# Token-block scaling and turning of x, k-outermost HGRN values over eight PSUM banks, and another order for modulation rows and weight remainders

## The chip, the cores and the metric

The kernel runs on all 8 cores of one Trainium2 chip. Each core computes the output of its own 128 tokens and reads the whole sequence; the cores don't exchange anything. The metric is the device time in microseconds (us) of the slowest core. Engines are named as in the profile: PE is TensorE (PEld its weight loads), DVE is VectorE, ACT is ScalarE, POOL is GpSimd, SP is SyncE, which here only issues DMAs.

## What is computed

One encoder layer over 1024 tokens of width 1024, cut to what matters here:

```python
mod = silu(c) @ w_ada + b_ada                    # six rows of 1024: shift1, scale1, gate1, shift2, scale2, gate2
h = rmsnorm(x, norm1_w) * (1 + scale1) + shift1
p = h @ w_in                                     # split into the inputs of three mixers and their gates
# neighbourhood attention, gated linear attention (GLA), HGRN2:
#   HGRN2: forget = lb + (1 - lb) * sigmoid(f), key = (1 - lb) * sigmoid(-f), value = i, both directions
x = x + gate1 * (merged @ w_out)
h = rmsnorm(x, norm2_w) * (1 + scale2) + shift2
x = x + gate2 * ((silu(h @ w_ffn_gate) * (h @ w_ffn_up)) @ w_ffn_down)
return rmsnorm(x, final_norm_w)
```

## The kernel before

**Split products.** Every large product is made of three: an fp32 operand is held as a high part (`HI`, `HS[:, k]`: ACT's copy into the format fp32r) and a low part (`LO`, `HS[:, 8 + k]`: the operand less its high part). `split_product` (L570) issues high x high, low x high and high x low for each k of eight. So a weight block needs a load into one of four 1 MB ring slots (`RAW`), ACT's `high_part` (L849) and then `low_part` (L514), the remainder, by DVE for the columns up to `low_split(p)` and by POOL for the others. For pieces 1 to 17 `low_split` is 0: POOL does all of it; for piece 0 DVE does.

**Pieces.** The work is a list of pieces, one weight block each, cut into units, one PSUM bank each. Pieces 0 and 1 are the two 256-column halves of the HGRN values (8 token blocks each), 2 to 5 the forget inputs of the four HGRN heads (`P_F`, units fa, fb, fb of 512 tokens), 6 the low-rank input (`P_LR`), 7 and 9 the GLA keys (`P_GK0`, `P_GK1`), 8 and 10 the GLA values (`P_GV0`, `P_GV1`), 11 and 12 the HGRN queries, 13 the GLA query, then neighbourhood attention (14 to 19), gates, projections, output and the feed-forward part. Each engine walks through the same list in its own queue: PE computes a unit into one of three banks, ACT evacuates it (`evacuate`), and DVE does the elementwise work of the piece.

**Keys.** For F piece h DVE runs `hgrn_keys(h)` (L1264): its first part after the first two evacuations, its tail after the third. The result is turned by PE in the next piece after its second unit (`KD_AT`), and the states are made after its third (`ST_AT`). Units of fb are evacuated into a single buffer, so ACT waits for the turn of the keys of the head before. `hgrn_logs` stands at piece 6, `gla_keys` at pieces 8 and 10, `own_sums` at 11. At piece 11 PE turns the gate columns of `MOD` and waits for all modulation rows; q is turned in piece 14 (`QT_AT`).

**Modulation.** Of the 48 modulation columns, 16 are needed for the first norm (e = 0 to 7, one of shift1 and one of scale1 each). They come from 1 MB loads: for three of them (`ADA_PE`) PE multiplies 16 blocks by a column, for the others DVE (`ada_rows`, L1179) makes two sums of products over 1024 and adds the bias. Rows e = 8 to 23 serve the rest of the layer; DVE does 8 to 15 before the first F piece, and then one e a piece.

**The front.** x comes turned (`xt`, feature by token, two loads). ACT squares each k, PE sums the squares with a matrix of ones into `PG`, ACT makes the reciprocal root for all tokens on all partitions (Ln, Exp), and DVE and POOL multiply four k each by it. Then ACT applies scale and shift, copies the high part, and POOL or DVE makes the low part. The values' k loop is inside the token block.

**The planner.** `STREAM` is the order of all loads in the single SP queue, which is strictly in order. For each load the module-level code picks the ring slot that comes free first, and sets `SPLIT_AT[p]`, the step at which ACT makes the high part of piece p: some pieces ahead, but not before the slot is free (`_from`). `LOW_AT[p]` is one step later, at most p. In each engine's loop all due parts come at the head of the step, DVE's modulation rows ahead of them, its key work behind.

Of the kernel before, what the change touches and what calls it, by code (L numbers as in the profile page):

```python
# [59 lines left out]
P_HGV = [piece("v", [("v", n) for n in range(8)], half=i, br=0) for i in range(2)]  # L60
# [53 lines left out]
_last, _loads = {}, [0] * RAWS  # L114


SPLIT_AT, ADA_AT = [], {}
_free, _from = [(-1, k) for k in range(RING)], 0
_free += [(JOINS[(k - RING) // 2][1] + 1, k) for k in range(RING, RAWS)]
for _e in STREAM:  # L120
    _free = [f for f in _free if _e[0] != "w" or _e[1] <= UNTIL.get(f[1], NP)]
# [7 lines left out]
    if _e[0] == "w":  # L129

        _ahead = 1 if _e[1] in (2, 3) else 2 if _e[1] < P_HQ[0] else 4 if _e[1] in P_OUT else 3
        SPLIT_AT.append(max(_e[1] - _ahead, _from))
        _free.append((_e[1] + 1, _k))
    else:
        _from += _e[1] >= 16
        ADA_AT[_e[1]] = _from
        _free.append((_from, _k))


def low_split(p):  # L140

    if p == 0:
        return COLS
# [6 lines left out]
NTH_DVE = [sum(SLOT[("w", q)] == SLOT[("w", n)] and low_split(q) > 0 for q in range(n + 1)) for n in range(NP)]  # L150
NTH_POOL = [sum(SLOT[("w", q)] == SLOT[("w", n)] and low_split(q) < COLS for q in range(n + 1)) for n in range(NP)]
# [3 lines left out]
PG_USES = (["rs"] + [f"st{c}" for c in range(6)] + ["base"] + [f"lv{l}" for l in range(NL)]  # L155
# [54 lines left out]
def build(nc, cvec, prm, cst, xt, xo, stream, lup, bias, nfin, nwb, out):  # L210
    ctx = ExitStack()
    with ctx:
        sem = lambda name: ctx.enter_context(nc.semaphore(name))
        raw_ld = [sem(f"raw_ld{k}") for k in range(RAWS)]
        w_dve = [sem(f"w_dve{k}") for k in range(RAWS)]
        w_pool = [sem(f"w_pool{k}") for k in range(RAWS)]
# [154 lines left out]
        SQ = [SQ0, at("SQ1", vo_at, [P, T])]  # L371
# [11 lines left out]
        CS = sb("CS", [P, KD])  # L383
# [37 lines left out]
        bank = lambda p, u: BANK[ring_no(p, u) % NBANK]  # L421
        ROWS = [slice(0, 64), slice(64, P)]
# [1272 lines left out]
```

## Time and profile before

The median of three runs is 701.36 us (686.86, 705.88 and 701.36).

| | core 1, the slowest |
|---|---|
| profiled execution | 704.7 us of span (cores: 677.5 to 704.7) |
| PE busy | 619.9 us, 88%, 3810 matmuls |
| DVE busy | 434.2 us, 62% |
| ACT busy | 339.8 us, 48% |
| POOL busy | 282.2 us, 40% |
| mean granted PE clock | 0.854 |
| chain that ended last | PE 63%, DVE 17%, ACT 7%, DMA 6%, issue 5%, POOL 1% |
| moved by DMA | 119.16 MB, 169 GB/s on average |

The profiled execution has no time of its own beside its span. The span runs from the first to the last instruction. Busy times overlap, as the engines work side by side. The granted clock is the share of its full rate of 2.4 GHz that PE was given; 0.50 is 1.2 GHz. The chain that ended last follows each wait back to what released it.

### The profile page before, as it was taken

What the parts mean: (1) busy time and instruction counts of PE and PEld (TensorE: products, weight loads), DVE (VectorE), ACT (ScalarE), POOL (GpSimd) and SP (SyncE); (2) the same over time, 40 slices, a digit from 0 to 9 for tenths busy, and PEclk for the clock granted to TensorE, in tenths of its full rate; (3) what the DMA queues carried; (4) which work ended last, traced back from release to release, by engine and by line L of the source; (5) the groups of instructions that cost most, each with busy time, mean ns of one, the idle gap of its engine ahead of it and who ended that gap; (6) DMA issues with size and microseconds to landing.
All of it is one profiled execution on the core that took longest, in us unless ns stands there. A gap on an engine that the chain in (4) does not pass through costs nothing.

```text
span 704.7 us, 9794 instructions; the slowest of 8 cores (677.5 to 704.7 us)
## 1 busy us (share of the span) xinstructions
PE 619.9 (88%) x3810; PEld 554.7 (79%) x3810; DVE 434.2 (62%) x629; ACT 339.8 (48%) x427; POOL 282.2 (40%) x97
## 2 busy tenths in 40 slices
PE   1980998969999998998699999999999775999995
PEld 0480997858888797798699999888898565899974
DVE  0599753598677355156056643243368966888896
ACT  2645322422324371362554430565699327888871
POOL 0093022521023211502732220123269723999994
PEclk9955899998888787789888887788899887999999
DMA  8964558212333403202710110999479768999920
GB/s 265 340 212 127 188 205 290 90 40 90 119 110 93 153 5 120 92 28 66 183 61 2 59 61 25 278 342 306 157 220 306 247 188 293 279 325 340 341 90 30
DMA packets 21557, 119.16 MB, mean 169 GB/s; under 512 B 2136, under 2 KB 6504, under 8 KB 8712
## 3 DMA queue, kind: packets, MB, share of 16 engines
q1 hardware_dynamic: 21512, 118.54, 51.7%
q8 instruction: 30, 0.49, 0.3%
q14 instruction: 15, 0.12, 0.1%
HBM read 118.00 MB, written 0.53 MB: 168 GB/s over the span
## 4 chain that ended last, share of the span: by engine, by line
PE 63%; DVE 17%; ACT 7%; DMA 6%; issue 5%; POOL 1%; SPq 0%; DVEq 0%; ACTq 0%; POOLq 0%
PE BANK L582 41%; PE PG L672 5%; DMA RAW<-in_stream 4%; DVE RAW L1185 3%; PE PG L697 3%; PE PM L683 3%; PE PG L774 2%; DVE PX L1243 2%; ACT HI L856 2%; DVE XT L1205 2%; DMA XT<-in_xt 2%; PE PG L745 2%; PE PG L718 2%; PE BANK L604 2%; PE PG L719 2%
## 5 line engine op out<-in xcount | busy, mean ns | idle before, releaser
L521 POOL TENSOR_TENSOR LO<-RAW,HI 128x768 fp32r<-128x768 f32 (+2 forms) x78 | 248.9, 3212 | 338.3 <-ACT HI L856 338.0
L582 PE MATMUL BANK<-HI,HS 128*128 128x256 f32 x1008 | 205.7, 306 | 17.3 <-issue 17.3
L582 PEld LDWEIGHTS BANK<-HI,HS 128*128 128x128 f32 x1008 | 176.1, 216 | 20.6 <-issue 19.6
L856 ACT ACTIVATE HI<-RAW 128x2048 fp32r<-128x2048 f32 (+1 forms) x79 | 150.3, 1906 | 70.3 <-DMA RAW<-in_stream 47.7
L582 PE MATMUL BANK<-LO,HS 128*128 128x256 f32 x504 | 152.9, 303 | 0.0
L521 DVE TENSOR_TENSOR LO<-RAW,HI 128x1280 fp32r<-128x1280 f32 (+2 forms) x61 | 131.1, 2163 | 14.4 <-ACT HI L856 6.8
L582 PE MATMUL BANK<-HS,HI 128*128 128x512 f32 (+1 forms) x416 | 132.2, 397 | 3.2 <-POOL LO L521 3.2
L582 PEld LDWEIGHTS BANK<-LO,HS 128*128 128x128 f32 x504 | 108.7, 216 | 0.0
L582 PEld LDWEIGHTS BANK<-HS,HI 128*128 128x128 f32 x416 | 85.0, 212 | 15.8 <-POOL LO L521 3.5
L1185 DVE CUSTOM_DVE_ANT_0 RAW<-RAW,CB 128x1024 f32<-128x1024 f32 x42 | 60.2, 1434 | 43.5 <-DMA RAW<-in_stream 42.3
L582 PE MATMUL BANK<-HS,LO 128*128 128x512 f32 (+1 forms) x208 | 81.9, 394 | 0.0
L582 PE MATMUL BANK<-HI,H2H 128*128 128x256 f32 x176 | 51.4, 292 | 5.3 <-DVE H2L L1428 3.7
L582 PE MATMUL BANK<-HI,H2L 128*128 128x256 f32 x176 | 49.7, 283 | 0.0
L582 PE MATMUL BANK<-LO,H2H 128*128 128x256 f32 x176 | 49.7, 283 | 0.0
L582 PEld LDWEIGHTS BANK<-HS,LO 128*128 128x128 f32 x208 | 44.1, 212 | 5.7
L582 PEld LDWEIGHTS BANK<-HI,H2H 128*128 128x128 f32 x176 | 33.9, 193 | 8.3 <-issue 7.7
L582 PEld LDWEIGHTS BANK<-HI,H2L 128*128 128x128 f32 x176 | 33.9, 193 | 0.0
L582 PEld LDWEIGHTS BANK<-LO,H2H 128*128 128x128 f32 x176 | 33.8, 192 | 0.0
L774 PE MATMUL PG<-SQ,CK 128*128 128x512 f32 x32 | 16.2, 669 | 15.9 <-ACT SQ L870 15.9
L541 POOL TENSOR_TENSOR XT<-XT,RSTD 128x1024 f32<-128x1024 f32 x4 | 12.2, 3086 | 35.3 <-ACT RSTD L875 35.3
L774 PEld LDWEIGHTS PG<-SQ,CK 128*128 128x128 f32 x32 | 6.8, 216 | 24.4 <-issue 23.1
L534 POOL TENSOR_TENSOR XB<-PXO 128x768 f32<-128x768 f32 x7 | 10.5, 1506 | 38.5 <-PE PG L719 38.4
(247 smaller groups left out, 901.9 us busy)
## 6 DMA issues: line engine op xcount, KB each, us to landing
RAW<-in_stream SPq DMA_DIRECT2D x102, 1024.0 KB, 8.1
XT<-in_xt SPq DMA_DIRECT2D x2, 2048.0 KB, 15.5
BIAS<-in_bias SPq DMA_DIRECT2D x8, 320.0 KB, 9.6
G<-gate_rows SPq DMA_DIRECT2D x2, 512.0 KB, 11.9
CSTG<-in_cst SPq DMA_DIRECT2D x1, 640.0 KB, 6.1
CB<-in_c SPq DMA_DIRECT2D x1, 512.0 KB, 3.9
RAW<-in_stream SPq DMA_DIRECT2D x1, 512.0 KB, 3.9
XO<-in_xo SPq DMA_DIRECT2D x1, 512.0 KB, 11.3
```

Source lines behind the costliest of these rows:

```text
L521: ins = engine.tensor_tensor(part(LO, k, *c), part(RAW, k, *c), high_cols(p, *c).bitcast(F32), ALU.subtract)
L582: last = pe.matmul(to, l, r, start=(k == 0 and m == 0), stop=(k == n - 1 and m == 2))
L604: last = pe.matmul(bank(p, 0)[:, 0:256], l[:, k, :], w, start=(k == 0 and m == 0), stop=(k == KD - 1 and m == 2))
L672: last = pe.matmul(PG[:, h * HALF:(h + 1) * HALF], l[:, t, :], wt(k, h * HALF, HALF)[r], start=(t == 0 and m == 0), stop=(t == KF - 1 and ...
L683: last = pe.transpose(PM[:, n * P:(n + 1) * P], src, IDENT)
L697: last = pe.matmul(PG[rows, d * P:(d + 1) * P], KDT[:, n, rows], (VA if d == 0 else V)[:, n, cols], start=(m == 0), stop=(m == len(ns) - 1))
L718: pe.matmul(to[:, :, s:], xf, cut(xf)[:, :, s:], start=True, stop=True)
L719: return pe.matmul(to[:, :, 0:s], xb, cut(xb)[:, :, 0:s], start=True, stop=True)
L745: last = pe.matmul(PG[:, lo:hi], NQ[rows, k // 2, :], NK[rows, k // 2, lo:hi], start=True, stop=True)
L774: last = pe.matmul(PG[:, h * HALF:(h + 1) * HALF], ONES, SQ[k % 2][:, h * HALF:(h + 1) * HALF], start=(k == 0), stop=(k == KD - 1))
L856: F(high_cols(p, 0, width), part(RAW, k, 0, width), ACT.Copy).then_inc(hi_done, 1)
L1185: step(dve.tensor_tensor_reduce(w, w, CB[:, :], 1.0, 0.0, ALU.mult, ALU.add, MOD[:, to:to + 1]))
```

## The change

- x comes by token block (`xall`, eight loads of 128 tokens by 1024). For each block ACT squares it with a running sum per token and takes the root, DVE takes the reciprocal and scales the block in place, PE turns its eight 128x128 squares into PG or PM by turns, and ACT and DVE copy half of it each to `XT`. The sum of squares on PE, `RSTD` and the products with it are gone, and POOL has no part in the front.
- All modulation rows are DVE's; `ADA_PE` is gone. For each k in order: rows, scale and shift and high part by ACT, low part by DVE.
- The HGRN value weights are two blocks of four k by all 512 columns. The products run k-outermost over eight banks (the three ring banks, `PV`, and two halves each of `PG` and `PM`). Their high and low parts are made in four halves by ACT and DVE between the k.
- The stream order and the slots of the early loads are other, with two more slots for the rows of the first norm. Rows 8 to 15 are at the four F pieces, two at each; 16 at piece 7, 17 to 19 at piece 8, 20 at 9, 21 to 23 at 10. At pieces 8 to 10 they stand behind the key work.
- For pieces 0 to 10 `low_split` is the whole width: the remainder is DVE's.
- What the planner's code gives: with the changed order `SPLIT_AT` of pieces 2 to 14 is 0, 1, 3, 4, 5, 6, 6, 7, 9, 9, 11, 11, 11 (before: 1, 2, 2, 3, 4, 5, 6, 7, 8, 9, 9, 10, 11), and `LOW_AT` is 1, 2, 4, 5, 6, 7, 7, 8, 10, 10, 12, 12, 12 (before: 2, 3, 3, 4, 5, 6, 7, 8, 9, 10, 10, 11, 12). Row 19's load waits for the end of piece 8, row 23's for the end of piece 10, and the loads of pieces 12, 13 and 14 stand behind row 23's in the queue.

The diff, cut to its core:

```diff
-P_HGV = [piece("v", [("v", n) for n in range(8)], half=i, br=0) for i in range(2)]
+P_V0 = [piece("v0", [("v0", n) for n in range(8)]), piece("v0", [])]
...
-ADA_PE = (0, 4, 6)
-ADA_FIRST = [1, 2, 3, 0, 4, 5, 7, 6]
-NORM_ORDER = [1, 2, 3, 0, 5, 7, 4, 6]
-STREAM = [("ada", e) for e in ADA_FIRST] + [("w", 0)] + [("ada", e) for e in range(8, 11)]
-STREAM += [("w", 1)] + [("ada", e) for e in range(11, 16)] + [("w", 2), ("w", 3)]
-for _e in range(16, NADA):
-    STREAM += [("ada", _e), ("w", _e - 12)]
-STREAM += [("w", n) for n in range(NADA - 12, NP)]
+ADA_AT = {8: P_F[0], 9: P_F[0], 10: P_F[1], 11: P_F[1], 12: P_F[2], 13: P_F[2], 14: P_F[3], 15: P_F[3],
+          16: P_GK0, 17: P_GV0, 18: P_GV0, 19: P_GV0, 20: P_GK1, 21: P_GV1, 22: P_GV1, 23: P_GV1}
+STREAM = [("ada", 0), ("w", 0)] + [("ada", e) for e in (1, 2, 3)] + [("w", 1)] + [("ada", e) for e in (4, 5, 6, 7)]
+STREAM += [("w", 2), ("w", 3)]
+for _n in range(4, P_HQ[0] + 3):
+    STREAM += [("ada", e) for e in range(NADA1, NADA) if ADA_AT[e] == _n - 2] + [("w", _n)]
+STREAM += [("w", n) for n in range(P_HQ[0] + 3, NP)]
...
-        _ahead = 1 if _e[1] in (2, 3) else 2 if _e[1] < P_HQ[0] else 4 if _e[1] in P_OUT else 3
+        _ahead = 2 if _e[1] < P_HQ[0] else 4 if _e[1] in P_OUT else 3
         SPLIT_AT.append(max(_e[1] - _ahead, _from))
         _free.append((_e[1] + 1, _k))
     else:
-        _from += _e[1] >= 16
-        ADA_AT[_e[1]] = _from
-        _free.append((_from, _k))
+        _free.append((ADA_AT[_e[1]] + 1, _k))
...
-    if p == 0:
+    if p < P_HQ[0]:
...
-            pool.wait_ge(rstd1, 1)
-            for k in NORM_ORDER[XR_DVE:]:
-                pool.tensor_tensor(XT[:, k, :], XT[:, k, :], RSTD[:, :], ALU.mult).then_inc(xr_pool, 1)
-
-            for n, k in enumerate(NORM_ORDER[:LO_POOL]):
-                pool.wait_ge(h_hi, n + 1)
-                pool.tensor_tensor(HS[:, KD + k, :], XT[:, k, :], HS[:, k, :].bitcast(F32), ALU.subtract).then_inc(h_lo, 1)
-            low = 0
+            low = 2
...
             pe.wait_ge(ck_ld, 16)
+            for t in range(8):
+                to = PM if t % 2 else PG
+                pe.wait_ge(x_scaled, t + 1)
+                if t >= 2:
+                    pe.wait_ge(xt_act, t - 1)
+                    pe.wait_ge(xt_dve, t - 1)
+                for k in range(KD):
+                    last = pe.transpose(to[:, k * P:(k + 1) * P], XTOK[:, t, k * P:(k + 1) * P], IDENT)
+                last.then_inc(x_turned, 1)
+
+            pe.wait_ge(xt_act, 8)
+            pe.wait_ge(xt_dve, 8)
             for k in range(KD):
-                pe.wait_ge(sq_ready, k + 1)
-                for h in range(2):
-                    last = pe.matmul(PG[:, h * HALF:(h + 1) * HALF], ONES, SQ[k % 2][:, h * HALF:(h + 1) * HALF],
-                                     start=(k == 0), stop=(k == KD - 1))
-                last.then_inc(sq_used, 1)
-            for n in range(len(ADA_PE)):
-                modulation(n)
-            pe.wait_ge(mod_read, len(ADA_PE))
-
-            for p in range(NP):
+                if k % 2 == 0:
+                    pe.wait_ge(vw_hi, k // 2 + 1)
+                    pe.wait_ge(vw_lo, k // 2 + 1)
+                pe.wait_ge(h_lo, k + 1)
+                c = slice(k % 4 * HALF, k % 4 * HALF + HALF)
+                wh, wl = HI[k // 4][:, c], LO[k // 4][:, c]
+                for t in range(8):
+                    hh, hl = HS[:, k, t * P:(t + 1) * P], HS[:, KD + k, t * P:(t + 1) * P]
+                    pe.matmul(v0_bank(t), hh, wh, start=(k == 0), stop=False)
+                    pe.matmul(v0_bank(t), hl, wh, start=False, stop=False)
+                    last = pe.matmul(v0_bank(t), hh, wl, start=False, stop=(k == KD - 1))
+                    if k == KD - 1:
...
+            for t in range(8 + 1):
+                if t < 8:
+                    act.wait_ge(x_ld[t], 16)
+                    step(F(JUNK[:, :], XTOK[:, t, :], ACT.Square, accum_out=SM[:, t:t + 1]))
+                    own(act, F(SM[:, 8 + t:9 + t], SM[:, t:t + 1], ACT.Sqrt, bias=EP[:, 0:1], scale=1.0 / D), norm_root)
+                if t:
+                    act.wait_ge(x_turned, t)
+                    src = (PM if (t - 1) % 2 else PG)[:, 0:ACT_TURNS * P].rearrange("p (k t) -> p k t", t=P)
+                    own(act, F(XT[:, 0:ACT_TURNS, (t - 1) * P:t * P], src, ACT.Copy), xt_act)
+
+            def v0_high(j):
+
+                act.wait_ge(vw_ld[j], 16)
+                c = slice(j % 2 * 1024, j % 2 * 1024 + 1024)
+                F(HI[j // 2][:, c], RAW[j // 2][:, c], ACT.Copy).then_inc(vw_hi, 1)
...
+            for t in range(8 + 1):
+                if t < 8:
+                    dve.wait_ge(norm_root, t + 1)
+                    step(dve.reciprocal(SM[:, 8 + t:9 + t], SM[:, 8 + t:9 + t]))
+                    own(dve, ts(XTOK[:, t, :], XTOK[:, t, :], SM[:, 8 + t:9 + t], None, ALU.mult), x_scaled)
+                if t:
+                    dve.wait_ge(x_turned, t)
+                    src = (PM if (t - 1) % 2 else PG)[:, ACT_TURNS * P:KD * P].rearrange("p (k t) -> p k t", t=P)
+                    own(dve, dve.tensor_copy(XT[:, ACT_TURNS:KD, (t - 1) * P:t * P], src), xt_dve)
...
+            def v0_low(j):
+
+                dve.wait_ge(vw_hi, j + 1)
+                c = slice(j % 2 * 1024, j % 2 * 1024 + 1024)
+                tt(LO[j // 2][:, c], RAW[j // 2][:, c], HI[j // 2][:, c].bitcast(F32), ALU.subtract).then_inc(vw_lo, 1)
+
+
+            for k in range(KD):
+                modulation(k)
+                if k in (0, 1, 4, 5):
+                    v0_low({0: 0, 1: 1, 4: 2, 5: 3}[k])
+                dve.wait_ge(h_hi, k + 1)
+                own(dve, tt(HS[:, KD + k, :], XT[:, k, :], HS[:, k, :].bitcast(F32), ALU.subtract), h_lo)
...
-                    if ADA_AT[e] == p != P_GV0:
+                    if ADA_AT[e] == p < P_GV0:
```

## Rows read from the trace of the kernel before

**Rows 1.** spans and mean granted clock of the cores

```profile
core 1: 704.7 us, clock 0.854
...
core 4: 677.5 us, clock 0.900
```

**Rows 2.** stretches, core 1: length, busy of PE PEld DVE ACT POOL, PEclk, DMA, GB/s

```profile
15.00:33.00 18.00, 16.16 (x32) 6.78 (x32) 8.20 (x18) 10.22 (x10) 0.00 (x0) 1.00 1.00 340
...
68.00:75.00 7.00, 6.25 (x29) 6.19 (x30) 5.74 (x9) 4.47 (x6) 0.00 (x0) 0.51 0.99 316
...
118.00:150.00 32.00, 27.50 (x120) 22.45 (x120) 19.72 (x24) 12.00 (x13) 16.62 (x4) 1.00 0.37 136
...
160.00:232.00 72.00, 72.00 (x326) 62.00 (x326) 55.17 (x117) 21.76 (x28) 13.23 (x3) 0.82 0.32 106
...
324.00:348.00 24.00, 17.97 (x149) 17.32 (x147) 5.54 (x10) 9.04 (x10) 9.23 (x3) 0.93 0.67 182
348.00:510.00 162.00, 160.17 (x1093) 150.32 (x1094) 72.92 (x95) 75.65 (x119) 41.40 (x21) 0.80 0.44 140
```

**Rows 3.** chain of waits, 0 to 121 us: start, length, what

```profile
2.11 12.46 DMA XT<-in_xt
```

**Rows 4.** chain of waits, 116 to 232 us

```profile
121.10 11.19 PE BANK L582 x48
...
184.34 2.66 PE PG L697 x20
...
209.50 12.61 PE BANK L582 x48
222.10 0.92 PE PM L683 x7
```

**Rows 5.** groups by shape, count | busy us, mean ns | idle before, releaser

```profile
L521 POOL TENSOR_TENSOR LO<-RAW,HI 128x2048 fp32r<-128x2048 f32 x17 | 79.5, 4677 | 208.8 <-ACT HI L856 208.7
...
L882 ACT ACTIVATE XT<-XT,MOD,SCL 128x1024 f32<-128x1024 f32 x8 | 9.9, 1235 | 16.3 <-DVE SCL L1197 10.7 <-DVE XT L1205 5.5
L883 ACT ACTIVATE HS<-XT 128x1024 fp32r<-128x1024 f32 x8 | 8.5, 1057 | 0.3
...
L1216 DVE TENSOR_TENSOR HS<-XT,HS 128x1024 fp32r<-128x1024 f32 x4 | 4.9, 1224 | 1.1 <-ACT HS L883 1.0
...
L521 DVE TENSOR_TENSOR LO<-RAW,HI 128x2048 fp32r<-128x2048 f32 x1 | 2.3, 2293 | 0.0
```

**Rows 6.** timeline of ACT, 130 to 140 us: start, length, instruction

```profile
137.75 0.60 ACT L930 ACTIVATE FB<-BANK 128x512 f32<-128x512 f32 x1 [2.04 <-PE BANK L582]
```

**Rows 7.** timeline of DVE, five places from 73 to 280 us

```profile
73.35 0.17 DVE L1220 TENSOR_TENSOR LB<-PRM 128x8 f32<-128x8 f32 x1
...
77.61 1.22 DVE L1185 CUSTOM_DVE_ANT_0 RAW<-RAW,CB 128x1024 f32<-128x1024 f32 x1
...
80.53 1.23 DVE L1185 CUSTOM_DVE_ANT_0 RAW<-RAW,CB 128x1024 f32<-128x1024 f32 x1
...
185.75 0.55 DVE L1280 TENSOR_SCALAR FB<-FB,LB 128x512 f32<-128x512 f32 x1 [1.99 <-ACTq L932]
...
190.19 1.93 DVE L1258 SCALAR_TENSOR_TENSOR KB<-KB,WW,PX 128x128 f32<-128x128 f32 x7
...
228.96 1.23 DVE L1185 CUSTOM_DVE_ANT_0 RAW<-RAW,CB 128x1024 f32<-128x1024 f32 x1
...
261.91 6.28 DVE L1258 SCALAR_TENSOR_TENSOR KB<-KB,WW,PX 128x128 f32<-128x128 f32 x7
...
277.10 1.22 DVE L1185 CUSTOM_DVE_ANT_0 RAW<-RAW,CB 128x1024 f32<-128x1024 f32 x1 [5.99 <-DMA RAW<-in_stream]
```

**Rows 8.** chain of waits, 318 to 350 us

```profile
325.29 0.39 ACT V L912
...
348.10 1.54 PE PM L683 x6
```

**Rows 9.** the stretch from 348 us of core 4

```profile
348.00:510.00 162.00, 158.12 (x1258) 149.38 (x1257) 90.27 (x113) 93.40 (x138) 55.36 (x28) 0.99 0.52 173
```

More of the change, by code:

```diff
@@ L113 @@
 SLOT, BEFORE, NTH_LOAD = {}, {}, {}
-_last, _loads = {}, [0] * RAWS
-SPLIT_AT, ADA_AT = [], {}
-_free, _from = [(-1, k) for k in range(RING)], 0
+_last, _loads = {}, [0] * (RAWS + 2)
+EARLY = [2, 3, RAWS, RAWS + 1]
+SPLIT_AT = []
+_free, _from = [(0, 2), (0, 3)], 0
 _free += [(JOINS[(k - RING) // 2][1] + 1, k) for k in range(RING, RAWS)]
 for _e in STREAM:
+    if _e[0] == "ada" and _e[1] < NADA1 or _e[0] == "w" and _e[1] < 2:
+        _k = EARLY[_e[1] % 4] if _e[0] == "ada" else _e[1]
+        SLOT[_e], BEFORE[_e] = _k, _last.get(_k)
+        _last[_k] = _e
+        _loads[_k] += _e[0] == "ada"
+        NTH_LOAD[_e] = _loads[_k]
+        if _e[0] == "w":
+            SPLIT_AT.append(0)
+            _free.append((2, _k))
+        continue
     _free = [f for f in _free if _e[0] != "w" or _e[1] <= UNTIL.get(f[1], NP)]
@@ L444, in _ @@
                         sp.wait_ge(unit_done, UNITS_TO[n])
[L445 to L446 removed]
                     else:
[L448 removed]
+                        sp.wait_ge(ada_used, n + 1)
                 elif SLOT[e] in ROOM_OF:
@@ L575, in split_product @@
                 for k, (lh, ll, rh, rl) in enumerate(terms):
-                    if ready is h_lo:
-                        pe.wait_ge(*((h_lo, k + 1) if k < LO_POOL else (h_dve, k + 1 - LO_POOL)))
-                    elif ready is not None and k % per == 0:
+                    if ready is not None and k % per == 0:
                         pe.wait_ge(ready, k // per + 1)
@@ L756, in attend @@
                     last.then_inc(pv_done, 1)
-            def modulation(n):
-                e = ("ada", ADA_PE[n])
-                pe.wait_ge(raw_ld[SLOT[e]], 16 * NTH_LOAD[e])
-                pe.wait_ge(c_ready, 1)
-                for j in range(2):
-                    for k in range(KD):
-                        last = pe.matmul(BANK[n][:, j:j + 1], RAW[SLOT[e]][:, k * 256 + j * P:k * 256 + (j + 1) * P],
-                                         CS[:, k:k + 1], start=(k == 0), stop=(k == KD - 1))
-                last.then_inc(mod_done, 1)
@@ L782, in _ @@
+            for p in range(2, NP):
                 for u in range(len(PIECES[p]["units"])):
@@ L897, in evacuate @@
                 act.wait_ge(unit_done, unit_no(p, u) + 1)
+                if kind == "v0":
+                    if u == 0:
+                        act.wait_ge(h_lo, KD)
+                    if u == OWN:
+                        ins = F(VO[:, 0, :], v0_bank(u), ACT.Copy)
+                    elif u in VAR:
+                        step(F(VA[:, u, :], v0_bank(u), ACT.Copy, scale=CK[:, CK_MA + u:CK_MA + u + 1]))
+                        ins = F(V[:, u, :], v0_bank(u), ACT.Copy, scale=CK[:, CK_MB + u:CK_MB + u + 1])
+                    else:
+                        ins = F(V[:, OTHER.index(u), :], v0_bank(u), ACT.Copy)
+                    step(ins)
+                    act.sem_inc(v_ready, 1)
+                    if u < NBANK:
+                        act.sem_inc(bank_free[u], 1)
+                    if u == 5:
+                        act.sem_inc(pg_free, 1)
+                    return
                 if kind == "v":
@@ L1062, in _ @@
                     evacuate(p, u)
-                    if high < NP and SPLIT_AT[high] <= p and p in MIDWAY and u >= (0 if p == P_F[0] else len(PIECES[p]["units"]) // 2):
+                    if high < NP and SPLIT_AT[high] <= p and p in MIDWAY and u >= len(PIECES[p]["units"]) // 2:
                         high_part(high)
@@ L1613, in stream_of @@
             i = pc.get("i", 0)
-            if kd == "v":
-                m = take((4640 if pc["br"] == 0 else 2048) + 256 * pc["half"])
+            if kd == "v0":
+                m = k_major(w[HALF * e:HALF * (e + 1), 4640:4640 + HALF])
+            elif kd == "v":
+                m = take(2048 + 256 * pc["half"])
             elif kd == "f":
```

161 lines of the change are left out of this document (64 added, 97 removed).

## The prediction

> **What bounds the kernel now.** I read the spans of the cores first: the slowest core, 1, has 704.7 us at a mean granted clock of 0.854, core 4 has 677.5 us at 0.900 [rows 1]. Then the stretches of core 1 [rows 2]: TensorE (PE) is full in nearly all of them, but hardly works before 68 us, and from 160 us it is granted 0.82. Then the chain of waits of the first 121 us: x has landed at 14.6 [rows 3], and what follows is the sum of squares on PE, the products with the root on VectorE (DVE) and GpSimd (POOL) side by side, and modulation rows. The value pieces lie between 68 and 118. Last the chain from 121 us on [rows 4]: the first forget piece (F0) begins at 121.1, released by POOL's remainder of its weights; in F0 and F1 the chain runs through DVE's key work, from 156 us through PE alone.
>
> I write F0 to F3, LR, GK0, GV0, GK1, GV1 for pieces 2 to 10, and sum against the 704.7 us execution. That is 3.3 above the median of 701.4; a shift found there is added to the median.
>
> **The front.** The sums of squares, the broadcast root and the eight multiplications by it leave; eight token blocks take their place. Per block ACT has a Square (1.06, as a copy of that width), a small root (0.2, as other tiny operations) and a copy of half a block from PSUM (0.60): 2.0 us with its waits. DVE has a reciprocal, a scaling (0.7 to 1.2) and a copy (0.6): less. PE has eight transposes; seven took 0.92 us at a grant of 0.82 [rows 2, 4], so 1.1, or 1.7 at 1.2 GHz. ACT sets the pace [rows 5, 6]. x lands in eight parts from about 8 us; 8.5 + 8 x 2.0 + a tail of 3.5 gives a turned x at 28 us (25 to 34: the low end is transfers alone, the high end 2.5 a block and a late first block).
>
> The 96 small PE matmuls of three modulation columns go, and these columns join DVE's rows. Then every k needs DVE's two modulation rows (77.61 to 80.53 = 2.92) and a scale (0.2), ACT's 1.24 and 1.06, and DVE's low part, 1.23 [rows 5, 7]. All of it is one chain, since DVE waits for ACT before it takes the next k: 6.8 us with the waits. The four half remainders of the value weights (1.2 each) lie in DVE's wait for ACT, and their high parts in ACT's wait for DVE: nothing, unless those gaps go. The first value matmul is at 34.8 us, the eighth pass at 82.4. A pass is 24 matmuls of 512 columns: 5.44 us at clock 1.00, from the end of 48 at 132.29 to the next evacuation at 137.75, or 12.61 for 48, 6.30, at 0.81 [rows 4, 6]; both lie under 6.8. So the passes hide, whatever the order of k. After the last low part DVE has the parameter work, 73.35 to 77.6 = 4.2 [rows 7], and now F0's remainder, 2.29 against POOL's 4.68 [rows 5]. The masks and the low-rank weights, moved in the SP queue behind row 4, land some 20 us before they are read: nothing. F0 starts at 82.4 + 4.2 + 2.3 = 88.9, where it was 121.1: **-32.2**. PSUM is drained by ACT meanwhile, one bank ahead of what F0 wants.
>
> **F0 to GK0, where I expect it to go back.** Units cost 5.44, so F0 ends at 105.2, and F1, with a turn of 0.9, at 122.4; POOL is silent, and keys of F0 (5.5 us, then a tail of 6.4 after the last evacuation) are just ready for the turn. The tail without POOL is 185.75 to 192.12, and begins some 1.4 after the unit, the two evacuations at 0.60 and the waits [rows 6, 7].
>
> Two things are moved onto DVE's own queue. Modulation rows 8 to 15 are now two pairs per F piece, 2.92 a pair. And the remainder of piece n is done by DVE at its step n for pieces 4, 5, 6, 7 and 10, because their transfers use slots 2 and 3, which the planner frees only after piece n-2: LOW_AT is 4, 5, 6, 7 and 10. DVE's step 4 comes after the keys of F1, which need F1's last unit. So F2 can't begin when F1 ends; it waits for 1.4 + 6.4 (tail), 5.84 (rows 12 and 13) and 2.3 (remainder) = 15.9. Before, POOL did it, with no place in that chain. The SP queue adds a little: weights 5 and rows 12, 13 are issued together at F1's end, and with 5.5 us for the first transfer and 3.1 for each further one (1.05 MB at 340 GB/s [rows 2]; DVE waited 5.99 for one [rows 7]) row pair 13 lands at +11.7, so the stall is 16.9; for F2 another 0.6, as DVE gets to F1's keys late. PE's states (2.7 [rows 4]) lie in the stall, which was path before. When PE came back from its idle time at 68 us it was granted 0.51, the 1.2 GHz level, for 6.25 us of work [rows 2], a loss of 3.1; I take 3.05 at each of four starts (bounds 0 and this; those idle times are the nearest to it).
> - F2: 122.4 + 17.5 = 139.9, ends 160.2.
> - F3: + 16.9 = 177.1, ends 197.4.
> - LR: + 7.8 + 1.2 (half a remainder, no rows) = 206.4, ends 220.3.
> - GK0: DVE has the logarithms until LR's end + 6.9 (228.96 against 222.1 [rows 4, 7]), then row pair 16 (2.9) and the remainder (2.3): + 12.1 = 232.4. It was 223.0. **+9.4**: the 32 us and the better clock of F1 to F3 have gone.
>
> **The rest.** GK0 takes 19.5 (was 18.6: one cold start, faster clock): +10.3. In GV0 and GV1 POOL's remainder stood beside DVE's key multiplications, which took 6.28 and 6.25 where they take 1.93 alone [rows 7]; both remainders are DVE's now, at other times, and PE waited for these keys: -8.7, +1.6. Rows 17 to 23 stand behind DVE's key work of GV0 to GV1. Row 19 waits for GV0's end, 23 for GV1's; the first is used before GK1 ends and hidden by it. Behind 23 in the SP queue stand the weights of pieces 12 to 14, and ACT takes all three high parts before it evacuates piece 11. From GV1's end to the turn of q it was 325.3 to 348.1 = 22.8 [rows 8]; now the three transfers land at +8.6, +11.7 and +14.8, POOL's three remainders follow one another (4.68 each) to +24.6, and a key unit ends at +27.8: **+5**. If those loads were ahead this would be 0. From there the code is as before.
>
> Sum: -32.2, +41.6, +0.9, -8.7, +5 = **+6.6**: 711 for this execution, 708 as median. Own range of this case 697 to 719 (front -3 to +6, cold starts down to half, the stalls' transfers -2 to +2).
>
> **Rivals.**
> B, slower: the granted 0.81 comes earlier. It is absent from 118 to 150 and there from 160 [rows 2]. The passes of 512 columns now begin at 35 us. If F0 to GK0 run at 0.81 it costs 6.30 - 5.44 in each of 16 units: +13.8, so 722. It decides as soon as F1 runs so and the gaps don't lift it. For: core 1 has it in all of the dense stretch from 160. Against: the gaps of 14 us; after lesser ones (core 1 near 324 to 348) 0.93 is seen [rows 2]. By the Trainium skill ("TensorE: Matmul & The Clock Gate", Part 1) a peak-current limit puts a whole die to 13/16 of the clock when a third core on it runs dense matmuls, as long as the load lasts; by that the time would be B's in F0 and F1, and A's wherever the load pauses. The granted 0.82 agrees with it [rows 2].
>
> C, faster: the gaps keep the die out of 0.81 in the later, dense part. From 348 to 510 core 1 got through 1093 PE instructions at 0.80 and core 4 through 1258 at 0.99 [rows 2, 9]: 162 x (1 - 1093/1258) = 21 us. 708 - 21 = 687, or less. Against: that stretch comes 120 us after the gaps.
>
> D, slower: in the value passes PE idles 1.4 of 6.8 us, and could be put down to 1.2 GHz; a pass of 10.9 is then the pace. If half the passes do, 4 x 4.1 less what it catches up: +10, 718. Against: in 118 to 150 PE idles 4.5 us of 32 and is granted 1.00 [rows 2]. The same page of the Trainium skill, in the same part, tells that an idle PE falls to the 1.2 GHz level and busy spells lift it; the row from 68 to 75 agrees [rows 2], and by this rule D and the cold starts are both at stake.
>
> G, much faster: the remainders are ready before their pieces, so the change doesn't put DVE on the path. Then the stalls (14.8 + 14.2 + 6.3 + 11.2 = 46.5) and the cold starts (12.2) go: about 650. Against: the order of DVE's queue in the code.
>
> **Numbers.** A .50 (faster .03, same .40, slower .07), B .22 (.00, .04, .18), C .14 (faster), D .08 (.00, .03, .05), G .06 (faster). Faster .23, same .47, slower .30; 2% (687 to 715) is about what a measurement of this kernel tells from no change, as its three runs lie between 686.9 and 705.9. The forecast is A's 708. The range is 687 to 726: A whole, B with some microseconds for a long front, C's upper half; G, C's rest and the far ends of B are the two in ten outside.
>
> **What would show it.** The first value matmul near 35 us and then passes 6.8 apart; F0 at about 89; POOL without remainders until piece 11; PE idle 14 us ahead of F2 and F3, 6 ahead of LR and 11 ahead of GK0, each ended by DVE's remainder, with granted clock 0.50 after it; GK0 near 232; in GV0 and GV1 the key multiplications 1.9 us; PE waiting for POOL at pieces 12 to 14. I would be wrong if the remainders of pieces 4 to 7 end ahead of PE, if passes are 8 us or more apart, or if the granted clock of the dense stretch behind 350 us differs from before.

## The result, and the profile after

The changed kernel takes 702.3 us in the median of four runs (701.2 to 703.5). The kernel before takes 694.1 in the median of four, but its runs fall into two groups (684.6 and 686.9, 701.4 and 705.9): a lower granted clock on part of the cores lengthened the upper two, among them the execution of 704.7 us that the prediction was summed against, and such runs are left out of every comparison. The ratio is 1.032 with a 95% interval of 1.021 to 1.043: **slower**. The two lower runs alone give 1.024, which is inside that interval. On a second chip the same two kernels gave 704.7 and 676.8, ratio 1.040 (1.035 to 1.044).

Cores of the changed kernel: span and mean granted clock. All eight lie within some 12 us of one another, where before they lay 27 apart [rows 1].

```profile
core 0: 699.9 us, clock 0.912
...
core 3: 687.7 us, clock 0.918
```

Its slowest core, 0, by stretches (us; PE, PEld, DVE, ACT, POOL busy with instruction counts; granted clock, DMA share, GB/s). These answer to [rows 2].

```profile
15.00:34.00 19.00, 12.82 (x62) 10.46 (x60) 11.56 (x21) 13.45 (x26) 0.00 (x0) 0.73 1.01 335
...
40.00:88.00 48.00, 41.66 (x168) 32.41 (x168) 33.36 (x60) 19.50 (x18) 0.00 (x0) 0.95 0.40 144
95.00:112.00 17.00, 17.00 (x75) 14.09 (x76) 10.64 (x21) 10.02 (x14) 0.00 (x0) 1.00 0.35 124
...
130.00:148.60 18.60, 0.95 (x9) 0.75 (x7) 17.52 (x42) 2.29 (x2) 0.00 (x0) 0.60 0.51 169
148.70:155.00 6.30, 6.30 (x17) 4.97 (x18) 0.00 (x0) 0.00 (x0) 0.00 (x0) 0.57 0.00 0
155.00:169.00 14.00, 14.00 (x69) 11.72 (x68) 5.06 (x12) 3.67 (x6) 0.00 (x0) 1.00 0.00 1
...
360.00:510.00 150.00, 144.58 (x1120) 135.90 (x1118) 86.36 (x103) 77.34 (x121) 44.60 (x22) 0.97 0.45 152
```

The value passes hide under the chain of k (40 to 88), F0 and F1 run at clock 1.00, and then comes the hole: from 130 to 148.6 PE works 0.95 us while VectorE (DVE) works 17.52. The 6.3 us after it are at clock 0.57. The chain of waits (start, length, what) shows the same hole four times; it answers to [rows 4]:

```profile
94.96 16.64 PE BANK L592 x72
...
140.49 1.22 DVE RAW L1227
...
146.34 2.30 DVE LO L541
148.68 13.67 PE BANK L592 x48
...
183.34 2.31 DVE LO L541
185.69 13.94 PE BANK L592 x48
...
213.70 1.24 DVE LO L541
214.98 13.02 PE BANK L592 x48
...
237.61 2.30 DVE LO L541
239.96 7.08 PE BANK L592 x24
```

F2, F3, LR and GK0 begin at 148.7, 185.7, 215.0 and 240.0, each released by DVE's remainder. F0 has gained 26 us (95.0, was 121.1), and GK0 has lost 17 (was 223.0 [rows 4]). PE's list of waits (total, times, longest) says it in one line:

```profile
PE BANK L592 <- DVE LO L541: 57.1, 10, 17.7
```

What DVE does in the first hole, and what ScalarE (ACT) had done long before (timelines: start, length, instruction, idle time before it):

```profile
122.57 1.23 DVE L1227 CUSTOM_DVE_ANT_0 RAW<-RAW,CB 128x1024 f32<-128x1024 f32 x1 [1.83 <-DMA RAW<-in_stream]
...
128.63 0.28 DVE L1300 TENSOR_SCALAR K<-KA,LB 128x128 f32<-128x128 f32 x1
...
138.52 1.93 DVE L1290 SCALAR_TENSOR_TENSOR KB<-KB,WW,PX 128x128 f32<-128x128 f32 x7
140.49 1.22 DVE L1227 CUSTOM_DVE_ANT_0 RAW<-RAW,CB 128x1024 f32<-128x1024 f32 x1
...
146.34 2.29 DVE L541 TENSOR_TENSOR LO<-RAW,HI 128x2048 fp32r<-128x2048 f32 x1
```

```profile
118.63 1.92 ACT L873 ACTIVATE HI<-RAW 128x2048 fp32r<-128x2048 f32 x1 [5.78 <-DMA RAW<-in_stream]
```

The high part of F2's weights is written at 120.6. Its remainder could follow at once; it begins at 146.3, behind rows 10 and 11, the keys of F1, and rows 12 and 13.

Two smaller losses come later. ACT takes the high parts of pieces 10 and 11 before GK1's first evacuations, and their transfers stood behind row 19 in the SP queue. The second of them, and the evacuations behind it:

```profile
298.54 1.91 ACT L873 ACTIVATE HI<-RAW 128x2048 fp32r<-128x2048 f32 x1 [4.53 <-DMA RAW<-in_stream]
300.35 1.29 ACT L978 ACTIVATE KB<-BANK 128x512 f32<-128x512 f32 x2
```

And from GV1's last evacuation (330.1) to that of the turned q (362.2) it is 32.1 us, where before it was 25.6 (325.29 [rows 8] to 350.90). DVE and POOL there:

```profile
338.22 26.47 DVE L1367 TENSOR_TENSOR_SCAN PXO<-CK,PXO 128x128 f32<-128x128 f32 x12
```

```profile
339.74 18.59 POOL L541 TENSOR_TENSOR LO<-RAW,HI 128x2048 fp32r<-128x2048 f32 x4 [34.65 <-ACT HI L873]
```

The twelve scans took 5.48 in the kernel before, when POOL was idle; here they take 26.47 beside four remainders. They end at 364.7, after q, so q did not wait for them: its way led through the high parts and POOL's remainders of those pieces.

### The profile page after: what moved, and what is told of

It is laid out like the page before. It is cut to its first block, busy times and chain, and to the rows that moved or that the text cites. A ratio compares the mean times of both kernels' runs of the same rounds, so it can differ in the third digit from the quotient of the medians.

```text
span 699.9 us, 9337 instructions; the slowest of 8 cores (687.7 to 699.9 us)
## 1 busy us (share of the span) xinstructions
PE 569.0 (81%) x3554; PEld 499.8 (71%) x3554; DVE 453.6 (65%) x679; ACT 342.8 (49%) x439; POOL 216.3 (31%) x79
## 4 chain that ended last, share of the span: by engine, by line
PE 54%; DVE 20%; ACT 11%; DMA 8%; issue 5%; POOL 1%; SPq 0%; DVEq 0%; ACTq 0%; POOLq 0%
PE BANK L592 38%; DMA RAW<-in_stream 7%; DVE RAW L1227 5%; PE PG L680 5%; DVE LO L541 3%; ACT HI L873 2%; PE PM L691 2%; PE BANK L613 1%; PE PG L726 1%; PE PG L753 1%; ACT XT L901 1%; DVE HS L1249 1%; PE PG L727 1%; ACT HS L902 1%; DMA XTOK<-in_xall 1%
## 5 line engine op out<-in xcount | busy, mean ns | idle before, releaser
L541 POOL TENSOR_TENSOR LO<-RAW,HI 128x768 fp32r<-128x768 f32 (+2 forms) x68 | 204.3, 3030 | 438.1 <-ACT HI L873 437.8
L592 PE MATMUL BANK<-HS,HI 128*128 128x512 f32 (+1 forms) x416 | 128.3, 387 | 53.0 <-DVE LO L541 51.5
L541 DVE TENSOR_TENSOR LO<-RAW,HI 128x1280 fp32r<-128x1280 f32 (+3 forms) x69 | 149.8, 2185 | 15.0 <-ACT HI L873 7.5
L592 PE MATMUL BANK<-HI,HS 128*128 128x256 f32 x752 | 143.2, 292 | 7.2 <-POOL LO L541 5.7
L592 PEld LDWEIGHTS BANK<-HS,HI 128*128 128x128 f32 x416 | 80.8, 200 | 67.6 <-DVE LO L541 52.7
L592 PEld LDWEIGHTS BANK<-HI,HS 128*128 128x128 f32 x752 | 120.8, 198 | 11.0 <-POOL LO L541 6.0
L592 PE MATMUL BANK<-LO,HS 128*128 128x256 f32 x376 | 108.2, 288 | 0.0
L592 PEld LDWEIGHTS BANK<-LO,HS 128*128 128x128 f32 x376 | 74.1, 197 | 0.0
L1367 DVE TENSOR_TENSOR_SCAN PXO<-CK,PXO 128x128 f32<-128x128 f32 x12 | 26.1, 2174 | 0.4
L901 ACT ACTIVATE XT<-XT,MOD,SCL 128x1024 f32<-128x1024 f32 x8 | 9.9, 1243 | 30.3 <-DVE SCL L1234 30.3
L788 PE MATMUL BANK<-HI,HS 128*128 128x512 f32 x24 | 10.8, 451 | 13.5 <-DVE HS L1249 13.5
```

The lines of the kernel that those rows point to most:

```text
L541: ins = engine.tensor_tensor(part(LO, k, *c), part(RAW, k, *c), high_cols(p, *c).bitcast(F32), ALU.subtract)
L592: last = pe.matmul(to, l, r, start=(k == 0 and m == 0), stop=(k == n - 1 and m == 2))
L788: pe.matmul(v0_bank(t), hh, wh, start=(k == 0), stop=False)
L901: step(F(XT[:, k, :], XT[:, k, :], ACT.Identity, scale=SCL[:, 0, k:k + 1], bias=MOD[:, k:k + 1]))
L1367: step(dve.tensor_tensor_scan(PXO[:, d, c, 1:], ONES, PXO[:, d, c, 1:], 0.0, ALU.mult, ALU.add))
```

## The experiments

Three theories stood. **Q**: the holes are the order of DVE's queue. **L**: transfers land too late, and the remainder would have waited anyway. **K**: the granted clock takes back what is won. Runs of one group share a chip; the kernel before took 677.06 in the first group, 676.78 in the second, 676.93 in the last.

**e1_pool**, one part undone:

```
 def low_split(p):
-    if p < P_HQ[0]:
+    if p < 2:
         return COLS
```

> The changed kernel with one part undone: the low remainders of pieces 2 to 10 go back to POOL, everything else (front, value passes, modulation rows) stays. Theory Q (the stalls at F2, F3, LR and GK0 are VectorE's queue: keys, rows and remainder in series, with the high part long there): in the changed kernel's trace the high part of F2 is written at 120.6 us and its remainder begins at 146.3, so on POOL it would be done at 125 and F2 starts without a stall at about 129 (was 148.7); F3, LR and GK0 likewise, GK0 at 185 to 195 (was 240). Of the 55 us, POOL's remainders beside the key multiplications of GV0 and GV1 take back up to 9: about 650 to 665 us. Theory L (the weights or rows land too late, the remainder would have waited anyway): F2 still starts after 140 and the time stays within 8 us of 702. Theory K (PE's clock: where PE runs without pauses it is granted 0.81 again, as in the kernel before from 155 to 320): GK0 early as under Q, but at a granted clock near 0.81 from F2 on, which takes back 15 to 30 us, 670 to 690.

Measured: 664.8 us, 0.981 of before (0.979 to 0.983), 40 us less than the changed kernel. POOL's remainder of F2, and PE at 130 to 160 in core 3 and in core 0:

```profile
123.39 4.57 POOL L541 TENSOR_TENSOR LO<-RAW,HI 128x2048 fp32r<-128x2048 f32 x1 [17.01 <-ACT HI L873]
```

```profile
130.00:160.00 30.00, 29.37 (x136) 25.13 (x135) 28.29 (x63) 8.04 (x12) 4.57 (x1) 0.81 0.35 111
```

```profile
130.00:160.00 30.00, 29.14 (x153) 24.65 (x152) 28.25 (x62) 9.33 (x13) 6.25 (x2) 1.00 0.53 175
```

PE is full where it had stood for 18 us. L falls: the weights were there. Four of eight cores are granted 0.81 in this stretch, the others about 1.00, so K is seen in part, yet the time is at the upper end of Q's range (650 to 665) and below K's.

**e2_swap**, only the order of two steps on DVE:

```
-                for e in range(NADA1, NADA): ... ada_rows(e)
                 while low < NP and LOW_AT[low] <= p and ...: low_part(dve, low)
+                for e in range(NADA1, NADA): ... ada_rows(e)
```

> The changed kernel, and on VectorE up to GK0 a piece's remainder comes ahead of that piece's modulation rows instead of behind them. Theory Q: F2 and F3 start 5.8 us earlier each (two rows of 2.9), GK0 2.9 earlier (one row), and the rows lie beside the piece's first matmuls: 14.6 us less in all, about 688 us, PE still waiting some 11 us for the remainder at F2 and F3. Theory L: no change, 702. Theory K: F2, F3 and GK0 as under Q, but the later clock gives half of it back, 695.

Measured: 690.3 us, 1.019 of before (1.017 to 1.021), 14.4 less than the changed kernel on this chip; 14.6 was worked out. The remainder now follows the keys directly, and the rows come behind it:

```profile
139.79 1.93 DVE L1290 SCALAR_TENSOR_TENSOR KB<-KB,WW,PX 128x128 f32<-128x128 f32 x7
141.75 2.29 DVE L541 TENSOR_TENSOR LO<-RAW,HI 128x2048 fp32r<-128x2048 f32 x1
143.96 1.22 DVE L1227 CUSTOM_DVE_ANT_0 RAW<-RAW,CB 128x1024 f32<-128x1024 f32 x1
```

PE's longest wait for a remainder is 13.4 (was 17.7). The rest of the hole is the keys' tail and a remainder that is due only in its own piece.

**e4_plan2** and **e4_plan2_pool**, a new layout of slots and rows (in short, not line by line):

```
+rows 8 to 23 in slot 0 (row 9 in 1), weights 4 to 13 in slots 1 to 3
-LOW_AT: 4:4, 5:5, 6:6, 7:7, 8:7, 9:8, 10:10
+LOW_AT: 4:3, 5:4, 6:5, 7:6, 8:7, 9:8, 10:9
+rows: F0 8 9; F1 10; F2 11; F3 12; LR 13 14; GK0 15 16; GV0 17-20; GK1 21; GV1 22 23
+remainder ahead of rows; ACT's high parts in F pieces behind the evacuations
```

> The changed kernel with its slots and rows laid out anew: weights of pieces 4 to 13 use three weight slots and the rows one (as in the kernel before), so that a remainder stands on VectorE one piece ahead of its use; the remainder stands ahead of the rows; rows 8 to 23 are spread one to a piece over F1 to F3, and otherwise put where VectorE was idle in the changed kernel's trace (before F0's first keys, in the wait for the logarithms of LR and of GV0 and GV1, before the keys of GV0); the high parts of F pieces stand behind the evacuations. The remainders stay on VectorE. Theory Q: VectorE has 12 of keys, 2.3 of remainder and 2.9 of a row in a piece of 16.2, so F pieces follow at 16.5 to 17.5: F2 at about 130, GK0 at 185 to 190, and the weights of pieces 10 to 14 come with or ahead of those of the changed kernel, the evacuation of q 55 us or more earlier: 640 to 655 us. Theory L: the row slot is loaded in series (7 of load, 2.9 of use), the rows are late and SP's queue holds the weights up: 665 to 690. Theory K: 0.81 from F2 on, 665 to 680.

> The same new layout, with the remainders of pieces 2 to 10 on POOL. Theory Q: VectorE is relieved of 2.3 us a piece, the F pieces run at PE's own 16.2, but the key multiplications beside POOL's remainders take longer in GV0 and GV1: within 5 us of the same layout with the remainders on VectorE. If the engine of the early remainders is what made the changed kernel slow, whatever the order, this one is 10 us or more faster than it; if it is the order alone, the two are the same.

Measured: 647.7 us, 0.957 of before (0.955 to 0.959), inside Q's 640 to 655, and 667.5, 0.985 (0.981 to 0.988). The first is 57 us less than the changed kernel, with the same front and the same engine for the remainders. Slots, rows and ACT's high parts moved together here, so the 57 belong to the layout as a whole. What PE still waited for between 95 and 330 us (total, times, longest):

```profile
PE PM L691 <- DVE KB L1290: 6.8, 2, 3.5
PE BANK L592 <- ACTq L949: 6.6, 1, 6.6
...
PE BANK L592 <- DVE LO L541: 0.8, 1, 0.8
```

The waits for remainders went from 51.5 (that stretch of the changed kernel) to 0.8. The second kernel is 20 us slower, where I had expected 5 at most. Its trace says why. POOL's remainder of one piece, and a DVE instruction of 7 columns beside it:

```profile
119.08 4.60 POOL L541 TENSOR_TENSOR LO<-RAW,HI 128x2048 fp32r<-128x2048 f32 x1 [12.51 <-ACT HI L873]
```

```profile
119.18 4.53 DVE L1279 COPY AT<-PX 128x7 f32<-128x7 f32 x1
```

The same copy takes 0.17 in the changed kernel. It ends when POOL ends. In this core every POOL remainder from 90 to 300 us met a DVE instruction that lasted until POOL's end or longer. So such a remainder held DVE up for most of its 4.6 us wherever DVE had work, and on DVE it costs 2.3: giving it to POOL relieved DVE of nothing here. PE's wait for the keys was 17.6 us instead of 6.8 (16.0 to 18.7 over the eight cores, instead of 5.1 to 6.9). That is 11 of the 20 us; some 4 more are waits for POOL's remainders (5.4 instead of 1.8), and the rest is not traced. The Trainium skill ("SBUF — State Buffer", section "SBUF: two separate sides") tells that VectorE and GpSimd share one pair of ports as an exclusive lock, held for a whole instruction. A VectorE operation needs it in a 2-port mode, or with two SBUF inputs while the GpSimd one reads SBUF. The rows agree: 4.53 for a copy of 7 columns, and 6.28 (at 292.28) for seven key multiplications that take 1.93 alone.

**b_dve**, that part of the change alone, in the kernel before:

```
 def low_split(p):
-    if p == 0:
+    if p < P_HQ[0]:
         return COLS
...                       # and LR's remainder, cut to its own width
```

> The kernel before with one part of the change alone: the remainders of pieces 1 to 10 on VectorE instead of POOL; rows, slots, front and value passes stay. Theory Q (order decides, not the engine): here rows come one to a piece and a remainder stands a piece ahead, so VectorE's extra 2.3 us a piece lie beside PE; the key multiplications are no longer stretched by POOL (6.3 to 1.9 for seven, three times on the path at most): 4 to 9 us faster than the kernel before. Theory P (POOL's remainders beside PE lower the granted clock: 0.79 in all cores from 200 to 300 in the kernel before, against 0.93 in the new layout with VectorE's remainders): the clock of F to GV0 goes to 0.9 or more, and the gain is 15 to 25 us. Theory S (VectorE is the scarce engine in F pieces): same or slower.

Measured: 692.5 us, 1.022 of before (1.016 to 1.027), 16 us slower where Q had 4 to 9 faster and P 15 to 25 faster; only S had the sign. PE waits twice for a remainder (total, times, longest):

```profile
PE BANK L583 <- DVE LO L522: 33.0, 2, 20.0
```

In that front DVE waits for the transfers of rows 8 to 15, and the remainder of the second value piece stands behind them:

```profile
114.16 0.80 PE L583 MATMUL BANK<-HI,HS 128*128 128x256 f32 x2 [19.95 <-DVE LO L522]
```

The other wait, 13.1 us up to 169.3, is the hole of the changed kernel once more: DVE ends F0's keys at 164.0, sums a row pair, and makes F1's remainder from 166.9 on, though "a remainder stands a piece ahead" had been expected. For F0 and F1 it did not, as `LOW_AT` is 2 and 3 there. From F1 on PE waits for no remainder, although DVE makes all of them up to piece 10. So by this trace it is again a place in DVE's queue that costs time; no run moved the rows in this kernel to test it. From 200 to 300 us PE is full at clock 1.00 in all eight cores; the kernel before, on another chip (**c_before**, 693.2 us), has 0.78 to 0.80 in all eight. Core 1 of the one, then core 5 of the other:

```profile
200.00:300.00 100.00, 99.15 (x581) 85.22 (x580) 62.64 (x134) 44.34 (x55) 6.73 (x2) 1.00 0.32 116
```

```profile
200.00:300.00 100.00, 96.71 (x495) 83.04 (x495) 49.44 (x100) 38.84 (x47) 22.84 (x5) 0.80 0.28 97
```

> The kernel before, for its trace on this chip: 675 to 680 us. If POOL's remainders beside PE were what lowers the granted clock, it shows 0.8 from 200 to 300 here too, as in the trace of the first chip; if the state of the chip does it, 0.9 to 1.0.

That chip gave before another time than the second chip did, and so the two clocks are not a comparison on one chip. Beside b_dve, on the same chip, P's gain is not there: the mean granted clock of the cores over the whole kernel is 0.93 for the kernel before and 0.92 for b_dve. And the kernel before, with the same remainders on POOL, has 0.93 on that chip and on the chip of p6, but 0.89 to 0.90 in c_before and in cores 2 to 7 of the execution of before in front of the prediction.

**f_fill**, PE kept busy in the holes:

```
+                for _ in range({P_F[2]: 77, P_F[3]: 75, P_LR: 38, P_GK0: 50}.get(p, 0)):
+                    pe.matmul(PV[:, :], HS[:, 0, 0:P], HS[:, 0, 0:HALF], start=True, stop=True)
                 for u in range(len(PIECES[p]["units"])):
```

> The changed kernel with PE kept busy in its four stalls: 77, 75, 38 and 50 extra matmuls (128x512 of the turned activations into the free PV bank) stand ahead of F2, F3, LR and GK0 and are thrown away. By the rate of the trace they last about as long as the stalls (17.7, 16.6, 9, 12 us). What the restart of PE at the low clock costs was put at 3.05 us a stall: if that is its size, 12 us less, about 690. Theory K (a die whose PE never pauses is granted 0.81): the fillers fill the pauses, the clock from F2 on falls to 0.81, and the time is 710 to 725. If restarts cost nothing: 702.

> The changed kernel itself once more, so that it stands beside the others on one chip: 695 to 703 us, some 3% above the kernel before.

Measured: 698.6 us, 1.032 of before (1.028 to 1.036), 6.1 less than the changed kernel beside it (**c_after**, 704.7, which is that kernel once more, just above its expected 703); 12 less had been expected. The fill before F2, and the stretch of core 2:

```profile
130.34 17.72 PE L796 MATMUL PV<-HS 128*128 128x512 f32 x77
148.62 0.50 PE L592 MATMUL BANK<-HS,HI 128*128 128x512 f32 x1 [0.56 <-DVE LO L541]
```

```profile
95.00:200.00 105.00, 104.44 (x491) 86.97 (x490) 64.53 (x154) 28.37 (x38) 0.00 (x0) 1.00 0.33 106
```

F2 begins at the same time, and its first evacuation comes 5.8 us later instead of 8.3. From start to first evacuation F2, F3, LR and GK0 take 5.8, 5.5, 5.5 and 5.7 in this core, where core 0 of the changed kernel has 8.3, 8.5, 7.6 and 7.1: a restart at the low clock cost 2.5, 3.1, 2.1 and 1.5, together 9.1, not four times 3.05. The extra matmuls outlasted the remainder by 1.3 us at F3 and 1.8 at LR, so that 6 us of the 9 reach the end. And K falls on this chip: with PE full from 95 to 240 (144.2 to 145.0 us busy) all eight cores are granted 1.00.

**p3**, **p5**, **p5_hq** and **p6** look for what is left in e4_plan2.

```
 p3     two rows to each of F1 to F3, the second behind the keys; one in LR, one in GK0
 p5     rows 12 to 15 among the level products of pieces 15 to 17; at most two to a piece before
 p5_hq  p5 + remainders of pieces 11 to 14 on DVE
 p6     p5_hq + weights of piece 18 loaded ahead of row 13; row 15 behind the last select
```

> The new layout (e4_plan2) with the rows moved once more: two rows to each of F1, F2 and F3, the second behind that piece's keys, one in LR's wait, one in GK0, so that none stands between GK0 and the keys of GV0 but one in its wait for the logarithm. In the trace of e4_plan2 PE waited 6.6 us in GV0 (ScalarE behind the keys of GV0, which began late behind two rows and their loads) and 3.5 for the turn of its keys. Theory Q: these go, F pieces cost 0.7 us more each at most: 6 to 10 us less than e4_plan2, 638 to 643 us by that run's chip. Theory L (one row slot loaded in series is the limit wherever the rows stand): no change.

> The new layout with four of the sixteen rows (12 to 15, which are first read by the second norm) moved out of the HGRN and GLA stages to the level products of pieces 15 to 17, where the queues of DMA are at 0.13 and VectorE at 0.6; the row slot is used again there, and the weights of pieces 18 and 19 are loaded one piece later. The others: two rows in F0 and F1, one in F2, F3, LR, GK0, two in GV0, one in GK1 and GV1. Theory Q (what is left of the wait in the new layouts is the rows' loads and reads in one slot; the kernel before with VectorE's remainders, with one row to a piece, took 119 us from the first LR evacuation to q's, e4_plan2 139): 10 to 20 us less than the 647 of e4_plan2 and p3, 627 to 637. Theory R (the level stage is PE's, and a row there delays its selects): what is won before is lost after, 640 to 650.

> p5, and the remainders of pieces 11 to 14 too on VectorE (2.3 each instead of POOL's 4.6, in series 18.5 for four in e4_plan2's trace). Theory Q: the key multiplications of GV1 are no longer stretched (6.3 to 1.9; PE waited 3.3 for the turn), and piece 14's remainder, ahead of q's turn, is done 2 to 3 us earlier: 4 to 7 us less than p5. Theory D (piece 14's weights are late on DMA whatever the engine): 3 us at most, from GV1 alone.

> p5_hq with the four late rows put where its trace showed no wait: the weights of piece 18 are loaded ahead of row 13 instead of behind it (in p5_hq ScalarE stood 15.7 us at piece 16 for them, and the level products behind it), their high part is made a piece later, and row 15 is read behind the last level's select. In p5_hq q was evacuated at 289 to 298, but from there to the first product of the norm's q took 104 us, where e4_plan2 took 86. Theory Q: the 104 fall to 88 to 92, and the time to 632 to 640. Theory R (each row read among the selects costs its own length and more): 98 or more, 643 to 650.

p3: 647.0 us, 0.955 (0.951 to 0.959), no change, as L had it: the wait in GV0 went, and one came in front of LR, whose first evacuation is 13 us behind F3's last instead of 7. ACT waits there 7.3 us for weights behind the rows, and DVE had two rows in F3. p5 and p5_hq ran on a chip where the kernel before took 690 at its best, and there is no clean comparison; their best runs were 653.9 and 649.1, above the 627 to 637 expected of p5. Their traces are of use still. In p5_hq q is evacuated at 297.5 in the slowest core, but from there to the first product of the norm's q it takes 104 us (85 in e4_plan2), largely by one wait of ACT:

```profile
346.71 1.91 ACT L875 ACTIVATE HI<-RAW 128x2048 fp32r<-128x2048 f32 x1 [15.88 <-DMA RAW<-in_stream]
```

The weights it waits for stood in the SP queue behind row 13, whose slot was free only when DVE had read row 12. p6 puts them ahead: that stretch takes 90 us (297.7 to 387.7), and the kernel 636.2 us, **0.941 of before (0.938 to 0.944)**, as expected, and 68 us less than the changed kernel on the second chip. The twelve scans, beside no POOL remainder:

```profile
269.16 5.47 DVE L1373 TENSOR_TENSOR_SCAN PXO<-CK,PXO 128x128 f32<-128x128 f32 x12
```

## Why the prediction was right or wrong

The time, 702, lies in the own range of the forecast (697 to 719), and the mechanism, four holes behind DVE's queue, is shown by e1_pool, e2_swap and e4_plan2. But the likeliest class (within 2%) was missed, and the 708 came near because errors of opposite sign met. By the traces, up to q's evacuation the change cost 11.3 us (350.9 to 362.2), where +6.6 was forecast: 7.6 more at GK0, 4.4 less from there to the end of GV1, 1.5 more behind it. The end of the kernel was 16.1 shorter than in the execution summed against.

- **The front: mis-sized.** x was turned at 34.1, forecast 28. The first block had landed at 10.25, a table load of 1.28 followed the first square, and the blocks came 2.75 apart (squares from 13.0 to 29.6), not 2.0: ACT waited for PE's transposes, which ran at a granted clock of 0.73. That was the high end of the bound. The chain of k (6.8), the hidden passes, the parameters (4.2) and the remainder (2.3) held, so F0 came 6.1 late, at 95.0, as the term said.
- **The holes: right.** Ahead of F3, LR and GK0 they are 17.1, 9.1 and 11.2 us (168.6 to 185.7, 205.9 to 215.0, 228.8 to 240.0); 16.9, 9.0 and 12.1 were worked out (the last from LR's end, from where it is 12.0). Ahead of F2, counted from the end of F1's units, it is 20.2 instead of 17.5: rows 10 and 11 landed so late that the keys of F1 began only at 128.6. GK0 came at 240.0 instead of 232.4: 6.1 of the front and 2.7 of this, less about 1.2, as the cold starts ahead of it cost less.
- **Cold starts: right in kind, mis-sized**: 2.5, 3.1, 2.1 and 1.5 instead of 3.05 each (f_fill).
- **GK0 to GV1: partly wrong.** The key multiplications take 1.93 as forecast. "The first is used before GK1 ends and hidden by it" failed: row 19 and the weights behind it held ACT until 300.4, and from GV0's last evacuation to GK1's first it was 18.3 us (13.9 before in core 1; 10.5 in e4_plan2, where those weights come in time). A second miss outweighs it: the sum kept the clock of before in GV0 to GV1. Core 1 had 0.75 to 0.80 there, and the changed kernel was granted 1.00 in GV0 and 0.93 in GK1 and GV1. So from GK0's start to GV1's last evacuation it took 90.1 us (240.0 to 330.1) instead of 102.3 (223.0 to 325.3): -12.2, where the forecast has +0.9 and -8.7.
- **HQ: right.** +6.5, forecast +5. It goes with the later loads: GV1's last evacuation to q's is 26.4 in e4_plan2, where POOL still makes these remainders, and 25.6 in p6. That the scans would stand beside POOL's series was not seen; in p6 the scans take 5.47 again.
- **"From there the code is as before": wrong as a time.** From q's evacuation to the end it was 353.8 us in the execution I summed against, at a clock of 0.80, and 337.7 after, at 0.97. Those 16 us belong to that execution, not to the change: core 4 of it had 0.99 [rows 9]. I had the evidence in [rows 1, 9] and should have summed against a core like that. On a base of 685 my +6.6 gives 692, the +11.3 of the traces gives 697, and 702 was measured. Of the last 5 some 2 lie in the end part (337.7, against 335.5 in core 2 before); the others are differences between executions that no trace here splits. So the forecast of 708 came near by luck: a base some 16 us too high met a loss some 10 us too small, and "within 2%" was named where the ratio says 3%, and 4% on the second chip.

The rivals. **B** (0.81 already from F0) is out: 1.00 there, and 1.00 even with the holes filled. The Trainium skill ("TensorE: Matmul & The Clock Gate", Part 1), from which B drew support, lets a third core with dense matmuls bring a die to 13/16; in f_fill all eight were full for 145 us at 1.00, so the measurement decides against it for this load. **C**'s clock came (0.97 from 360 to 510, where core 1 before had 0.80), but not because of the gaps: core 4 before had 0.99 there without them [rows 9], and f_fill, also without, 0.98 to 1.00. **D** is out: 0.95 in the passes, which kept to 6.8. **G** was not what happened, but its 650 us is what the kernel takes when the remainders are in time: 647.7.

What stays open: what brings the 0.8. POOL's remainders beside a full PE are not enough: the kernel before has them on every chip, and its mean granted clock was 0.93 on two chips, and 0.89 to 0.90 in before and in c_before. They may not be needed either: in one run of p5_hq, where DVE makes the remainders up to piece 14, four cores had 0.78 to 0.79 over the whole kernel. The nearest pair on one chip, between 95 and 200 us, has 0.98 to 1.00 without them (e4_plan2) and 0.95 to 0.98 with them and more gaps (e4_plan2_pool), but four cores of e1_pool had 0.82. So the chip or its state enters, and no run here tells how. The front's 6 us were read from the trace and not tested.

## What to carry to other kernels

When work is moved to another engine, ask what stands in front of it in that engine's queue, not only what it costs: the same 2.3 us remainder was worth +40 or -20 us, depending on whether its place in the order was behind or ahead of work that needs the piece before. A buffer plan sets that place (a slot freed one piece later makes every step behind it late), so change plan and order together. And sum against a core or an execution whose clock is the usual one.

## What the runs showed of the hardware that was not expected

- A VectorE instruction, however small, can last as long as the GpSimd one beside it: 0.17 to 4.53 us for a copy of 7 columns, 5.5 to 26.5 for twelve scans beside four remainders.
- All eight TensorEs at work without a pause for 145 us were granted 1.00 throughout, with GpSimd idle (second chip).
- A restart of TensorE from the 1.2 GHz level, after 9 to 18 us with hardly any work, cost 1.5 to 3.1 us in the first unit (7.1 to 8.5 against 5.5 to 5.8).
- The kernel before had a mean granted clock of 0.93 on two chips, where it took 677 us, and of 0.89 to 0.90 in the executions before (cores 2 to 7) and c_before, where its best runs took 685 and 690.
